# MLP weight units of one row tile by 1,024 columns in place of two row tiles by 512 columns

## The chip, the cores and the metric

The kernel runs on the eight cores of one Trainium2 chip, without any exchange between them: each core computes 128 of the 1,024 sequence rows and reads every weight matrix itself. The metric is the device time of the slowest core in microseconds.

## What is computed

One layer of a streaming encoder in float32: two token mixers merged by gates, a cross attention, and an MLP with squared ReLU, each on RMS-normalized input. The change touches the MLP alone:

```python
D_MODEL = 1024
D_FF = 4 * D_MODEL
...
        hn = rmsnorm(h, norm_mlp_g[l])
        h = h + jnp.square(jax.nn.relu(hn @ w_ff1[l])) @ w_ff2[l]
    return rmsnorm(h, final_norm_g)
```

For a core's 128 rows that is 128x1024 times w_ff1 (1024x4096, "up"), then 128x4096 times w_ff2 (4096x1024, "down"): 33.6 MB of weights.

## The kernel before

**Units.** All weights of the program are cut into 170 units of 128x1024 floats (512 KB), listed in `UNITS` in the order of their use; the last 64 are the MLP's. A unit is `(matrix, row, column, row tiles)`: with two row tiles, each of the 128 partitions gets two pieces of 512 floats (2 KB) from memory, one from each tile of 128 rows. `w_ff1` has rows of 16 KB, `w_ff2` of 4 KB.

**The path of a unit.** SP issues its load into a raw slot (`w_raw`, line 700). ACT rounds it to `w_hi` (line 1236), DVE subtracts to get `w_lo` (line 1594), and TensorE (PE) makes three float32r products, hi times hi, hi times lo and lo times hi (`product`, lines 854 to 856), for each of its 128x512 halves: six matmuls per unit. The raw slot is free again when DVE has taken `w_lo`; the split slot (`w_hi`, `w_lo`) when PE has read the unit. In the MLP a unit cycles through 14 raw slots and 8 split slots. These tables (`RAW`, `SPLIT`) are computed from the order of the steps.

**The order.** It is written out by hand, once in `_schedule` (which numbers PE's steps and places their PSUM banks) and once for each engine's queue. Each engine runs its queue in order. `high_for(step)` on ACT and `split_for(step)` on DVE put in, ahead of an instruction that belongs to a step, the splits of all units that the step needs and some more (up to 5 more on ACT at an "up" or 3 more on DVE, 4 at a transpose on ACT); a split is held back only where its slot would come free after that step.

**The MLP before.** "Up" has eight blocks of 512 hidden columns. Blocks 0 and 1 run interleaved (`two`), the others one at a time, four units each, one PSUM bank each. When block i is done, ACT takes it out of the bank with ReLU (line 1549) and squares it (line 1551) into `ff_natural`, which holds two blocks; PE transposes it (line 879) after the four units of block i+1; ACT and DVE split the transposed block into `ff_t_hi` and `ff_t_lo`. "Down" then runs 16 units for output columns 0 to 511 and 16 units for columns 512 to 1023. When the first half is done, DVE adds it to the residual, GpSimd multiplies it by the final gain and ACT sums its squares, beside the second half's products. After the last product come the second half's add (line 2017), the sum of squares, the root on GpSimd, the scaling and the store.

Of the kernel before, what the change touches and what calls it, by code (L numbers as in the profile page):

```python
# [27 lines left out]
ACT = mybir.ActivationFunctionType  # L28
# [3 lines left out]
P = 128  # L32
S = 1024
D = 1024
KT = D // P
# [69 lines left out]

def _place(what, bank=None, high=False):
    if bank is None:
        bank = _turn[0] % 4
        _turn[0] += 1
    BANK[what] = (bank, _fills[bank], _highs[bank])  # L110
    _fills[bank] += 1
    _highs[bank] += high
# [23 lines left out]
def _schedule():  # L136
# [44 lines left out]
    _pair("up", "w_ff1")  # L181
    for i in range(2, D_FF // HALF):
        wide(("up", i), "w_ff1", 0, i * HALF)
    for i in range(2):
        wide(("down", i), "w_ff2", 0, i * HALF, D_FF // (2 * P))
# [166 lines left out]
    two("up", {1: lambda: _transposes("h mlp", 1)})  # L352
    _transposes("ff", 0)
    for i in range(2, D_FF // HALF):
        _place(("up", i))
        linear("up", i)
        _transposes("ff", i - 1)
    for i in range(2):
        _place(("down", i))
        linear("down", i, lo=0, hi=4)  # L360
        if i == 0:
            _transposes("ff", D_FF // HALF - 1)
        linear("down", i, lo=4, hi=16)
# [66 lines left out]
def build(nc, t, out):  # L430
    ctx = ExitStack()
    with ctx:
# [407 lines left out]
        def _(pe):  # L840
# [362 lines left out]
            two("up", A0, "h mlp", {1: lambda: h_transposes("h mlp", "co", 1)})  # L1203
            ff_transposes(0)
            for i in range(2, D_FF // HALF):
                half("up", i, A0)
                ff_transposes(i - 1)
            for i in range(2):
                for j in range(16):
                    if i == 0 and j == 4:  # L1210
                        ff_transposes(D_FF // HALF - 1)
                    if i == 0 and j % 2 == 0:
                        wait_taken("ff", j // 2)
                    linear(("down", i), j, FIRST["down", i] + j, FTH, FTL, last=15)
# [3 lines left out]
        def _(act):  # L1218
# [271 lines left out]
            def h_square(name, source, column, i):  # L1490
                high_for(*source, i, 15 if source[0] == "down" else 3)
                act.wait_ge(*in_sbuf(*source, i))
                square((name, i), H[:, i * HALF:(i + 1) * HALF], SQ[:], SS[:, column + i:column + i + 1],
                       scale=D ** -0.5)
# [49 lines left out]
            high_for("up", 0, 3)  # L1544
            act.wait_ge(rstd_ready, NORM["h2"])
            for i in range(D_FF // HALF):
                finished("up", i, 3)
                bank = BANK["up", i][0]
                A(FN[:, i % 2, :], PS[bank], ACT.Relu, scale=RS[:, C_H2:C_H2 + 1]).then_inc(bank_free[bank], 1)
                act.wait_ge(*in_sbuf("up", i))  # L1550
                A(FN[:, i % 2, :], FN[:, i % 2, :], ACT.Square).then_inc(ff_squared, 1)
                if i:
                    ff_high(i - 1)
            ff_high(D_FF // HALF - 1)
            h_square("h3", ("down",), C_H3, 0)
            high_for("down", 1, 15)
# [12 lines left out]
        def _(dve):  # L1569
# [424 lines left out]
            split_for("up", 1, 1)  # L1994
# [6 lines left out]
            split_for("up", 1, 3)  # L2001
            for i in range(2, D_FF // HALF):
                split_for("up", i, 1)
                ff_low(i - 2)
                split_for("up", i, 3)
            ff_low(D_FF // HALF - 2)
            ff_low(D_FF // HALF - 1)
            for i in range(2):
                for j in range(0, 15, 2):
                    split_for("down", i, j)  # L2010
                if i == 0:
                    add_to_h("down", 0, 15)
            finished("down", 1, 15)
# [61 lines left out]
```

## Time and profile before

| | us |
|---|---|
| median of 3 runs | 522.36 |
| the runs | 521.95 to 578.39 |
| the profiled execution | 522.84 |
| its span, slowest core (core 5) | 521.0 |
| spans of the eight cores | 514.7 to 521.0 |

The profile shows one execution on its slowest core, in microseconds from the first instruction to the last. The execution's own time is 1.84 us longer than its span.

### The profile page before, as it was taken

How to read it: one execution, taken by the hardware profiler on the slowest of the kernel's cores; microseconds unless marked ns; L12 is line 12 of the kernel's file. 1: busy time of each engine (PE TensorE's matmuls, PEld its weight loads, DVE VectorE, ACT ScalarE, POOL GpSimd, SP SyncE). 2: the span in 40 equal slices, each digit the busy share in tenths (PEclk: the TensorE clock that was granted, in tenths of full speed). 3: DMA queues.
4: the chain of work that ended last, by engine and by line, in shares of the span. 5: the costliest groups of instructions: out<-in, count | busy, mean ns of one | idle time of the engine just before them, and what ended most of it. 6: DMA issues, size and time to landing. Idle time of an engine off the chain costs nothing.

```text
span 521.0 us, 7266 instructions; the slowest of 8 cores (514.7 to 521.0 us)
## 1 busy us (share of the span) xinstructions
PE 487.2 (94%) x2810; PEld 421.5 (81%) x2810; DVE 368.0 (71%) x463; ACT 285.5 (55%) x423; POOL 84.1 (16%) x64
## 2 busy tenths in 40 slices
PE   0799999999999999999999899999998999999894
PEld 0588878899888998789989797789887878887673
DVE  0789996783457525770189879989785589969694
ACT  1782353331233114842257698676685579987573
POOL 0203331351142512240141100000000010000010
PEclk9999999999999999999999999999999999999999
DMA  6993606542166415483089799999993999999981
GB/s 160 274 318 96 174 29 189 149 147 81 29 175 171 153 42 111 116 225 115 1 201 289 202 314 319 332 298 320 319 282 119 281 310 308 294 326 302 302 285 47
DMA packets 65347, 106.87 MB, mean 205 GB/s; under 512 B 3321, under 2 KB 25210, under 8 KB 65058
## 3 DMA queue, kind: packets, MB, share of 16 engines
q1 hardware_dynamic: 63874, 103.98, 68.4%
q10 hardware_dynamic: 1440, 2.45, 1.4%
q8 instruction: 22, 0.36, 0.3%
q14 instruction: 11, 0.09, 0.0%
HBM read 103.75 MB, written 2.66 MB: 204 GB/s over the span
## 4 chain that ended last, share of the span: by engine, by line
PE 59%; DVE 16%; DMA 8%; issue 6%; ACT 6%; SPq 2%; POOL 1%; POOLq 0%; ACTq 0%; DVEq 0%
PE bank L854 17%; PE bank L856 17%; PE bank L855 16%; DVE w_lo L1594 8%; DMA w_raw<-in_w_ff 6%; PE transpose_banks L879 3%; DMA w_raw<-in_w_in 2%; ACT w_hi L1236 2%; PE bank L940 2%; SPq L707 1%; PE score_banks L925 1%; PE score_banks L924 1%; DVE x_t_squared L1661 1%; DVE x_t_squared L1659 1%; ACT x_t_squared L1267 1%
## 5 line engine op out<-in xcount | busy, mean ns | idle before, releaser
L1594 DVE TENSOR_TENSOR w_lo<-w_raw,w_hi 128x1024 fp32r<-128x1024 f32 x170 | 206.9, 1254 | 27.9 <-POOL w_hi L783 14.0
L1236 ACT ACTIVATE w_hi<-w_raw 128x1024 fp32r<-128x1024 f32 x128 | 129.9, 1053 | 25.7 <-DMA w_raw<-in_w_ff 12.0
L854 PE MATMUL bank<-w_hi,x_t_hi 128*128 128x256 f32 (+1 forms) x288 | 86.8, 301 | 1.1 <-DVE w_lo L1594 1.1
L856 PE MATMUL bank<-w_hi,x_t_lo 128*128 128x256 f32 (+1 forms) x288 | 84.9, 295 | 0.0
L855 PE MATMUL bank<-w_lo,x_t_hi 128*128 128x256 f32 (+1 forms) x288 | 84.9, 295 | 0.0
L783 POOL TENSOR_SCALAR w_hi<-w_raw 128x1024 fp32r<-128x1024 f32 x38 | 47.4, 1256 | 129.3 <-PE bank L856 92.1
L854 PE MATMUL bank<-x_t_hi,w_hi 128*128 128x512 f32 x128 | 52.0, 406 | 16.7 <-DVE x_t_lo L1651 15.5
L854 PEld LDWEIGHTS bank<-w_hi,x_t_hi 128*128 128x128 f32 x288 | 55.1, 191 | 3.5 <-DVE w_lo L1594 1.3
L855 PEld LDWEIGHTS bank<-w_lo,x_t_hi 128*128 128x128 f32 x288 | 55.1, 191 | 1.6 <-issue 0.5
L856 PEld LDWEIGHTS bank<-w_hi,x_t_lo 128*128 128x128 f32 x288 | 55.1, 191 | 1.3
L1731 DVE CUSTOM_DVE_ANT_0 scores<-score_banks,bias_tile 128x1024 f32<-128x1024 f32 x16 | 19.6, 1225 | 51.0 <-PE score_banks L925 50.5
L855 PE MATMUL bank<-x_t_lo,w_hi 128*128 128x512 f32 x128 | 50.8, 397 | 0.0
L856 PE MATMUL bank<-x_t_hi,w_lo 128*128 128x512 f32 x128 | 50.7, 396 | 0.0
L854 PE MATMUL bank<-w_hi,act_t_hi 128*128 128x512 f32 (+1 forms) x120 | 47.4, 395 | 1.1 <-DVE act_t_lo L1916 0.8
L1298 ACT ACTIVATE values<-bank,rstd 128x256 f32<-128x256 f32 x32 | 13.3, 471 | 61.4 <-PE bank L856 60.8
L856 PE MATMUL bank<-w_hi,act_t_lo 128*128 128x512 f32 (+1 forms) x120 | 46.0, 383 | 0.0
L855 PE MATMUL bank<-w_lo,act_t_hi 128*128 128x512 f32 (+1 forms) x120 | 45.9, 383 | 0.0
L854 PEld LDWEIGHTS bank<-x_t_hi,w_hi 128*128 128x128 f32 x128 | 24.6, 192 | 22.8 <-DVE w_lo L1594 15.5
L1304 ACT ACTIVATE scores<-scores,neg_max 128x1024 f32<-128x1024 f32 x16 | 18.4, 1153 | 28.4 <-DVE neg_max L1731 28.4
L827 POOL TENSOR_TENSOR rstd<-variance,lambda_parts 128x1 f32<-128x1 f32 (+1 forms) x4 | 6.0, 1490 | 166.5 <-DVE variance L1628 150.8
L1286 ACT ACTIVATE keys_hi_lo<-bank 64x512 fp32r<-64x512 f32 x16 | 9.5, 591 | 39.8 <-DVE bank L1685 39.8
L856 PEld LDWEIGHTS bank<-x_t_hi,w_lo 128*128 128x128 f32 x128 | 24.6, 192 | 5.4
(213 smaller groups left out, 947.1 us busy)
## 6 DMA issues: line engine op xcount, KB each, us to landing
w_raw<-in_w_ff SPq DMA_DIRECT2D x64, 512.0 KB, 13.3
w_raw<-in_w_in SPq DMA_DIRECT2D x32, 512.0 KB, 10.6
w_raw<-in_w_gate SPq DMA_DIRECT2D x16, 512.0 KB, 11.2
w_raw<-in_w_ckv SPq DMA_DIRECT2D x16, 512.0 KB, 14.1
x_t<-in_x_keys_t SPq DMA_DIRECT2D x8, 512.0 KB, 12.6
bias_tile<-row_scratch SPq DMA_DIRECT2D x8, 512.0 KB, 6.0
w_raw<-in_w_b_proj SPq DMA_DIRECT2D x8, 512.0 KB, 12.6
w_raw<-in_w_a_proj SPq DMA_DIRECT2D x8, 512.0 KB, 13.0
```

Source lines behind the costliest of these rows:

```text
L783: nc.gpsimd.tensor_scalar(WH[slot][:], WR[RAW[u][0]][:], 1.0, 1.0, ALU.mult, ALU.mult).then_inc(w_hi, 1)
L854: mm(acc, ah, bh, start=start, stop=False)
L855: mm(acc, ah, bl, start=False, stop=False)
L856: return mm(acc, al, bh, start=False, stop=stop)
L879: ins = nc.tensor.transpose(bank[:, c:c + n], tile, IDN[0:n, 0:n])
L940: ins = mm(acc[:, 0:P], AT[:, i, :], VS[:, 2 * i + h % 2, :], start=(i == 0), stop=(i == ST - 1))
L1236: A(WH[slot][:], WR[RAW[high][0]][:], ACT.Copy).then_inc(w_hi_act, 1)
L1286: A(KS[0:DH, 0, r], PS[half][0:DH, :], ACT.Copy)
L1298: ins = A(VS[:, 2 * n:2 * n + 2, :], tiles(PS[BANK["v", pair, j][0]])[:, 2 * i:2 * i + 2, :], ACT.Copy, scale=RS[:, C_X + n:C_X + n + 1])
L1304: A(PM[:, m, :], PM[:, m, :], ACT.Exp, scale=-1.0, bias=NM[:, h % 2, m:m + 1], accum_out=LS[:, h, m:m + 1]).then_inc(exp_done, 1)
L1594: V.tensor_tensor(WL[slot][:], WR[RAW[split][0]][:], WH[slot][:].bitcast(F32), ALU.subtract).then_inc(w_lo, 1)
L1731: signal_free(V.tensor_tensor_reduce(out=PM[:, m, :], in0=SC[:, :], in1=BT[:], scale=-(DH ** -0.5), scalar=3e38, op0=ALU.add, op1=ALU.min, ...
```

## The change

The MLP's 64 units are cut as one row tile by 1,024 columns: each partition gets one piece of 4 KB. A unit stays 512 KB and stays 128x1024 in SBUF. "Up" runs in four groups `g` of eight units; a unit feeds both blocks 2g and 2g+1, which sit in two banks and are done together at the group's end. Their transposes come after the second and the fourth unit of the next group. "Down" runs 28 units for both output halves at once, in two banks; the last four units are read twice, first all four for half 0, then all four for half 1.

```diff
+def _rows(name, matrix, col, count):
+    FIRST[name] = len(UNITS)
+    for k in range(count):
+        UNIT[name, k] = len(UNITS)
+        UNITS.append((matrix, k * P, col, 1))
...
-    _pair("up", "w_ff1")
-    for i in range(2, D_FF // HALF):
-        wide(("up", i), "w_ff1", 0, i * HALF)
-    for i in range(2):
-        wide(("down", i), "w_ff2", 0, i * HALF, D_FF // (2 * P))
+    for g in range(D_FF // D):
+        _rows(("up", g), "w_ff1", g * D, KT)
+    _rows(("down",), "w_ff2", 0, D_FF // P)
...
-            two("up", A0, "h mlp", {1: lambda: h_transposes("h mlp", "co", 1)})
-            ff_transposes(0)
-            for i in range(2, D_FF // HALF):
-                half("up", i, A0)
-                ff_transposes(i - 1)
-            for i in range(2):
-                for j in range(16):
-                    if i == 0 and j == 4:
-                        ff_transposes(D_FF // HALF - 1)
...
-                    linear(("down", i), j, FIRST["down", i] + j, FTH, FTL, last=15)
+            def both(name, k, banks, a, wh, wl, stop, halves=range(2)):
+                for i in halves:
+                    acc = fill((name, banks + i)) if k == 0 else PS[BANK[name, banks + i][0]]
+                    c = slice(i * HALF, (i + 1) * HALF)
+                    ins = product(acc, a[0][:, k, :], a[1][:, k, :], wh[:, 0, c], wl[:, 0, c], k == 0, k == stop)
+                ins.then_inc(tensor_done, 1)
+            for g in range(D_FF // D):
+                for k in range(KT):
...
+                    both("up", k, 2 * g, A0, *unit(UNIT[("up", g), k]), KT - 1)
+                    if g == 0 and k == 1:
+                        h_transposes("h mlp", "co", 1)
+                    if g and k in (1, 3):
+                        ff_transposes(2 * g - 2 + k // 2)
+            for k in range(D_FF // P - 4):
...
+                both("down", k, 0, (FTH, FTL), *unit(UNIT[("down",), k]), None)
+                if k in (1, 3):
+                    ff_transposes(D_FF // HALF - 2 + k // 2)
+            for i in range(2):
+                for k in range(D_FF // P - 4, D_FF // P):
+                    both("down", k, 0, (FTH, FTL), *unit(UNIT[("down",), k]), D_FF // P - 1, halves=(i,))
...
+            for g in range(D_FF // D):
+                for i in (2 * g, 2 * g + 1):
+                    finished("up", g, KT - 1)
+                    bank = BANK["up", i][0]
+                    A(FN[:, i % 2, :], PS[bank], ACT.Relu, scale=RS[:, C_H2:C_H2 + 1]).then_inc(bank_free[bank], 1)
+                    act.wait_ge(*in_sbuf("up", i))
+                    A(FN[:, i % 2, :], FN[:, i % 2, :], ACT.Square).then_inc(ff_squared, 1)
+                for i in (2 * g, 2 * g + 1):
+                    ff_high(i)
```

On SP every MLP load changes its shape, and none its place. Two loads of `w_ff1`, before and then after (the line number moves from 700 to 712):

```order
L700 DMA w_raw_105<-in_w_ff 128x2x512
L700 DMA w_raw_161<-in_w_ff 128x2x512
...
L712 DMA w_raw_105<-in_w_ff 128x1024
L712 DMA w_raw_161<-in_w_ff 128x1024
```

The number and order of SP's 195 instructions, and the slots they load into, are the same. On ACT, the stretch around one ReLU in the middle of "up", before; `bank1` to `bank3` are the blocks' PSUM banks and `w_hi_8` and the like the split slots:

```order
L1236 ACTIVATE w_hi_10_129<-w_raw_16_171 128x1024
L1549 ACTIVATE ff_natural_97<-bank1,rstd_146 128x512
L1551 ACTIVATE ff_natural_97<-ff_natural_97 128x512
L1309 ACTIVATE ff_t_hi_98<-transpose_banks 128x512
L1236 ACTIVATE w_hi_11_131<-w_raw_17_172 128x1024
L1236 ACTIVATE w_hi_2_111<-w_raw_8_163 128x1024
L1236 ACTIVATE w_hi_0_109<-w_raw_9_164 128x1024
L1236 ACTIVATE w_hi_3_112<-w_raw_4_159 128x1024
L1549 ACTIVATE ff_natural_97<-bank2,rstd_146 128x512
```

The same place on ACT after the change, from the end of the second group (its blocks are in `bank0` and `bank1`):

```order
L1263 ACTIVATE w_hi_10_129<-w_raw_16_171 128x1024
L1577 ACTIVATE ff_natural_97<-bank0,rstd_146 128x512
L1579 ACTIVATE ff_natural_97<-ff_natural_97 128x512
L1577 ACTIVATE ff_natural_97<-bank1,rstd_146 128x512
L1579 ACTIVATE ff_natural_97<-ff_natural_97 128x512
L1263 ACTIVATE w_hi_11_131<-w_raw_17_172 128x1024
L1336 ACTIVATE ff_t_hi_98<-transpose_banks 128x512
L1263 ACTIVATE w_hi_2_111<-w_raw_8_163 128x1024
L1263 ACTIVATE w_hi_0_109<-w_raw_9_164 128x1024
L1336 ACTIVATE ff_t_hi_98<-transpose_banks 128x512
L1263 ACTIVATE w_hi_3_112<-w_raw_4_159 128x1024
```

Before, each four splits stand between two ReLUs. Now both ReLUs of a group stand together, one split between the second square and the first `ff_t_hi`, two more ahead of the second, and five between it and the next ReLU. On PE, the hi-times-hi and following products at the very end, before (the last two units, both into `bank3`):

```order
L854 MATMUL bank3<-w_hi_2_111,ff_t_hi_98 128x512
L855 MATMUL bank3<-w_lo_2_115,ff_t_hi_98 128x512
L856 MATMUL bank3<-w_hi_2_111,ff_t_lo_99 128x512
...
L854 MATMUL bank3<-w_hi_0_109,ff_t_hi_98 128x512
L855 MATMUL bank3<-w_lo_0_113,ff_t_hi_98 128x512
L856 MATMUL bank3<-w_hi_0_109,ff_t_lo_99 128x512
```

And after (the last unit, in split slot 0, for half 0 in `bank2`, then the four last units for half 1 in `bank3`, of which the first and the last are shown):

```order
L866 MATMUL bank2<-w_hi_0_109,ff_t_hi_98 128x512
L867 MATMUL bank2<-w_lo_0_113,ff_t_hi_98 128x512
L868 MATMUL bank2<-w_hi_0_109,ff_t_lo_99 128x512
L866 MATMUL bank3<-w_hi_10_129,ff_t_hi_98 128x512
...
L868 MATMUL bank3<-w_hi_0_109,ff_t_lo_99 128x512
```

The last unit is now followed by twelve products of half 1. In total PE has the same matmuls and the same transposes, and ACT, DVE and GpSimd have the same instructions, of the same shapes.

## Rows read from the trace of the kernel before

**Rows 1.** The page: its head, then busy time by engine.

```profile
span 521.0 us, 7266 instructions; the slowest of 8 cores (514.7 to 521.0 us)
...
PE 487.2 (94%) x2810; PEld 421.5 (81%) x2810; DVE 368.0 (71%) x463; ACT 285.5 (55%) x423; POOL 84.1 (16%) x64
```

**Rows 2.** Span and mean granted clock of core 7.

```profile
core 7: 518.8 us, clock 0.995
```

**Rows 3.** Stretches of core 5: length, busy by engine, PEclk, DMA share, GB/s.

```profile
395.00:407.00 12.00, 10.12 (x52) 8.24 (x51) 6.10 (x7) 6.19 (x9) 0.00 (x0) 1.00 0.36 82
410.00:460.00 50.00, 49.20 (x231) 39.87 (x230) 45.57 (x47) 43.88 (x57) 1.46 (x1) 1.00 1.00 309
460.00:500.00 40.00, 37.76 (x167) 29.51 (x166) 31.08 (x29) 28.94 (x33) 2.20 (x1) 1.00 1.00 310
```

**Rows 4.** The chain that ended last, core 5: start, us, what.

```profile
450.83 14.96 DMA w_raw<-in_w_ff
...
475.93 16.61 DMA w_raw<-in_w_ff
```

**Rows 5.** Order of time, core 5: ACT's last split, then DVE's last six.

```profile
509.69 1.06 ACT L1236 ACTIVATE w_hi<-w_raw 128x1024 fp32r<-128x1024 f32 x1 [0.21 <-DMA w_raw<-in_w_ff]
...
504.35 7.67 DVE L1594 TENSOR_TENSOR w_lo<-w_raw,w_hi 128x1024 fp32r<-128x1024 f32 x6 [0.38 <-ACT w_hi L1236]
```

**Rows 6.** Order of time, PE of core 5: the MLP's first and last matmul.

```profile
418.61 0.50 PE L854 MATMUL bank<-w_hi,act_t_hi 128*128 128x512 f32 x1 [0.78 <-DVE act_t_lo L1916]
...
513.80 0.39 PE L856 MATMUL bank<-w_hi,ff_t_lo 128*128 128x512 f32 x1
```

**Rows 7.** The same for core 7, with the third from last.

```profile
420.09 0.49 PE L854 MATMUL bank<-w_hi,act_t_hi 128*128 128x512 f32 x1 [0.77 <-DVE act_t_lo L1916]
...
511.12 0.39 PE L854 MATMUL bank<-w_hi,ff_t_hi 128*128 128x512 f32 x1
...
511.57 0.39 PE L856 MATMUL bank<-w_hi,ff_t_lo 128*128 128x512 f32 x1
```

**Rows 8.** DMA queue, core 5, 410 to 500: packets, MB, share of 16 engines.

```profile
q1 hardware_dynamic: 14419, 27.80, 99.9%
```

**Rows 9.** The same, core 0, 162 to 165, with packet sizes.

```profile
DMA packets 279, 1.02 MB, mean 339 GB/s; under 512 B 31, under 2 KB 31, under 8 KB 279
...
q1 hardware_dynamic: 279, 1.02, 99.7%
```

**Rows 10.** The same, core 7, 163 to 166.

```profile
q1 hardware_dynamic: 242, 0.86, 88.5%
```

**Rows 11.** The same, core 5, 277 to 283.

```profile
DMA packets 1627, 1.76 MB, mean 294 GB/s; under 512 B 53, under 2 KB 1583, under 8 KB 1625
...
q1 hardware_dynamic: 1625, 1.74, 99.8%
```

**Rows 12.** The same, core 5, 262 to 266, the load of the bias tile.

```profile
q1 hardware_dynamic: 140, 0.62, 99.6%
```

**Rows 13.** Order of time, ACT of core 5: two successive blocks of "up".

```profile
442.83 0.68 ACT L1549 ACTIVATE ff_natural<-bank,rstd 128x512 f32<-128x512 f32 x1
443.54 0.63 ACT L1551 ACTIVATE ff_natural<-ff_natural 128x512 f32<-128x512 f32 x1
...
448.35 0.67 ACT L1549 ACTIVATE ff_natural<-bank,rstd 128x512 f32<-128x512 f32 x1
```

**Rows 14.** The chain that ended last: PE's transposes after two successive blocks.

```profile
436.24 0.44 PE transpose_banks L879 x4
...
442.17 0.44 PE transpose_banks L879 x4
```

**Rows 15.** Order of time, core 5: gain of half 0, add of half 1.

```profile
495.56 2.20 POOL L835 TENSOR_TENSOR natural<-residual,final_gain 128x512 f32<-128x512 f32 x1 [66.95 <-DVE residual L1948]
...
514.23 0.76 DVE L2017 TENSOR_TENSOR residual<-bank,residual 128x256 f32<-128x256 f32 x2 [2.21 <-PE bank L856]
515.89 0.16 DVE L1628 TENSOR_TENSOR variance<-sum_squares 128x1 f32<-128x1 f32 x1 [0.44 <-ACT h_squared L1252]
```

More of the change, by code:

```diff
@@ L351, in _schedule @@
                6: lambda: _transposes("h mlp", 0)}, (4, 5))
-    two("up", {1: lambda: _transposes("h mlp", 1)})
-    _transposes("ff", 0)
-    for i in range(2, D_FF // HALF):
-        _place(("up", i))
-        linear("up", i)
-        _transposes("ff", i - 1)
+    for g in range(D_FF // D):
+        for i in range(2):
+            _place(("up", 2 * g + i))
+        for k in range(KT):
+            _step("up", g, k, units=[UNIT[("up", g), k]])
+            if g == 0 and k == 1:
+                _transposes("h mlp", 1)
+            if g and k in (1, 3):
+                _transposes("ff", 2 * g - 2 + k // 2)
     for i in range(2):
         _place(("down", i))
[L360 to L363, printed above, removed]
+    for k in range(D_FF // P - 4):
+        _step("down", k, units=[UNIT[("down",), k]])
+        if k in (1, 3):
+            _transposes("ff", D_FF // HALF - 2 + k // 2)
+    for i in range(2):
+        for k in range(D_FF // P - 4, D_FF // P):
+            _step("down", i, k, units=[UNIT[("down",), k]])
 _schedule()
@@ L1490, in h_square @@
             def h_square(name, source, column, i):
-                high_for(*source, i, 15 if source[0] == "down" else 3)
+                high_for(*source, i, D_FF // P - 1 if source[0] == "down" else 3)
                 act.wait_ge(*in_sbuf(*source, i))
@@ L1542, in ff_high @@
                 columns_high(FTH[:, 4 * i:4 * i + 4, :], "ff", i)
-            high_for("up", 0, 3)
+            high_for("up", 0, KT - 1)
             act.wait_ge(rstd_ready, NORM["h2"])
[L1546 to L1554, printed above, removed]
+            for g in range(D_FF // D):
+                for i in (2 * g, 2 * g + 1):
[6 more added lines that the diff above has]
+                    ff_high(i)
             h_square("h3", ("down",), C_H3, 0)
-            high_for("down", 1, 15)
+            high_for("down", 1, D_FF // P - 1)
             for i in range(1, 3):
@@ L1993, in _ @@
                 scaled_low(0, "h mlp", i)
-            split_for("up", 1, 1)
+            split_for("up", 0, 3)
             variance_of_h("h2", C_H2)
@@ L1999, in ff_low @@
                 columns_low(FTH[:, ks, :], FTL[:, ks, :], "ff", i)
[L2001 to L2007, printed above, removed]
-            for i in range(2):
[L2009 to L2013, printed above, removed]
+            split_for("up", 0, KT - 1)
+            for g in range(1, D_FF // D):
+                for i in range(2):
+                    split_for("up", g, 2 * i + 1)
+                    ff_low(2 * g - 2 + i)
+                split_for("up", g, KT - 1)
+            for i in range(2):
+                split_for("down", 2 * i + 1)
+                ff_low(D_FF // HALF - 2 + i)
+            for k in range(5, D_FF // P - 4, 2):
+                split_for("down", k)
+            for k in range(D_FF // P - 4, D_FF // P):
+                split_for("down", 0, k)
+            add_to_h("down", 0, D_FF // P - 1)
+            finished("down", 1, D_FF // P - 1)
             dve.wait_ge(final_gain_loaded, 16)
```

14 lines of the change are left out of this document (11 added, 3 removed).

## Prediction

> **What bounds the kernel now.** I read the page's head first: PE is busy for 94% of the span [rows 1], which suggests a kernel bound by PE throughout. By stretches this is not so. From 395 to 407 us the DMA engines move only 82 GB/s: the raw slots are full. From 410 on they are busy without a gap (share 1.00) at 309 and then 310 GB/s, to 500 [rows 3]. In the first of these stretches PE is busy for 49.2 of 50 us, in the second for 37.8 of 40: it first lives on what had been loaded ahead, then starves. The chain that ended last says the same, with two long pieces of `w_ff` loads at 450.8 and 475.9 [rows 4]. So the MLP on core 5 is bound by its loads from about 475 us on.
>
> The end of the loads sets the end of the kernel. ACT's last split starts at 509.7, waiting for its load, DVE's last ends at 504.35 + 7.67 = 512.0 [rows 5], PE's last matmul ends at 513.8 + 0.4 = 514.2 [rows 6]. Behind that come 521.0 - 514.2 = 6.8 us of norm and store.
>
> How far could it fall without the wait? Core 7 starts its MLP at 420.09 and ends it at 511.57 + 0.39 = 511.96: 91.9 us [rows 7]. Matmuls start 0.225 us apart there (two from 511.12 to 511.57), so 384 of them are 86.4 us, and nine sets of transposes at 0.44 us [rows 14] another 4.0: 90.4 of the 91.9 are work. Core 7 is bound by PE almost throughout. Core 5, which starts at 418.61, would end at 418.6 + 91.9 = 510.5 if its loads were always there: it loses 3.7 us to them. Core 7's span is 518.8 [rows 2], so taking all load waits away can save 521.0 - 518.8 = 2.2 us and no more. This bounds the gain, however fast the loads become.
>
> **What the change does to the loads.** The same 64 units of 524,288 bytes go in the same order into the same slots; only the pieces grow from 2 to 4 KB. Now: 27.80 MB in 0.999 x 90 us is 309 GB/s [rows 8], or 1.70 us per unit. What 4-KB pieces cost in the MLP no row shows. The nearest are whole rows of 4 KB, of the memory tokens: on core 0, 1.02 MB in 0.997 x 3 us, 341 GB/s [rows 9], 1.54 us per unit; its 248 packets above 2 KB make up all of it. On core 7, 0.86 MB in 0.885 x 3 us, 324 GB/s [rows 10], 1.62 us. Call the saving per unit s: 0.16 by the one, 0.08 by the other. In the other direction stands a stretch of mostly 1-KB pieces with one load of 4-KB rows among them: 1.74 MB in 0.998 x 6 us, 291 GB/s [rows 11], 1.80 us, s = -0.10. The far end is the bias tile: its 4-KB pieces move at 0.62/(0.996 x 4) = 156 GB/s [rows 12]. But its 128 rows overlap and all lie in one stretch of 4.6 KB of memory, which no two pieces of the weights do, so I leave it out of the range and keep it as the mechanism of a rival. I take s = 0.08, the more cautious of the two rows that carry 4-KB pieces of disjoint memory.
>
> 53 units are moved from 410 to 500 (27.80 / 0.524), so the last landing moves by 53s, or 4.2 us, earlier: from 509.7 to 505.4. What lands before 407 waits for slots anyway and gains nothing.
>
> The Trainium skill (DMA: Bandwidth & Descriptors, Why small descriptors are slow) puts a fixed cost of about three bus cycles on each packet, beside one cycle per 32 bytes: 67 cycles for 2 KB, 131 for 4 KB. An estimate from that page is a saving of 2.2%, half of what I take, and the sum by it would be 53 x 0.038 = 2 us, with core 5 ending near 513.6 in place of 514.2. The 324 and 341 GB/s [rows 9, 10] speak for more than that.
>
> **What it does to the tail.** Before, PE's last unit of six matmuls starts at 513.8 - 5 x 0.225 = 512.7, 0.7 us after the last split. Now three matmuls finish half 0 and twelve follow for half 1: 15 x 0.225 = 3.4 us, plus 0.2 for the last one's end. With the loads as before, core 5's PE would end at 512.0 + 3.6 = 515.6 in place of 514.2: +1.4 us. With the loads earlier it ends at the later of 515.6 - 53s and the PE bound: s = 0.08 gives 511.4. On core 7, whose slack is larger, the bound of 511.96 holds. So above s = (515.6 - 512.0)/53 = 0.07, core 7 decides; below s = 1.4/53 = 0.026 the change loses.
>
> Half 0's closing work had the whole second half of "down" as cover; now it has twelve matmuls, 2.7 us. DVE's add 0.7 and GpSimd's gain 2.2 [rows 15] end about 0.2 us after PE. The next thing GpSimd must do waits for the variance, ready 1.9 us after PE's end (515.9 plus 0.2 against 514.2) [rows 15]. Cost nothing, with 1.7 us to spare. Without that cover it would be the 2.2 us.
>
> **What it does in "up".** PE's matmuls, its weight loads and its waits for `w_lo` are as many as before. ACT's two ReLUs now stand together at a group's end. A unit takes PE (5.93 - 0.44)/4 = 1.37 us between two transposes [rows 14]. The first transposes come two units later, 2.7 us; they need one ReLU and one square, 0.68 + 0.63 and hand-overs [rows 13], 1.4 us. That leaves 1.3 us of slack, where there were four units before. Behind the ReLUs, on ACT's queue, five splits in a row must fit before the next ReLU. Two blocks take ACT 2 x 5.52 = 11.0 us (442.83 to 448.35) [rows 13], two blocks of PE 2 x 5.93 = 11.9 (436.24 to 442.17) [rows 14]. It fits: cost nothing, with 0.9 us per group and the 1.3 us to spare. ACT's wait for the group's end holds up its splits, and DVE's behind them, but five units ahead are split by then, 6.9 us of PE. DVE's two `ff_t_lo` per group keep their place between splits. SP is moved past nothing.
>
> **The sum.** The slowest core becomes core 7 with 518.8 in place of 521.0: -2.2 us on the execution of 522.84, 520.6. That execution lies 0.5 us above the median of 522.36, so I give 520.2 as the new median.
>
> **Rivals.** (1) *The loads are no faster.* If the rate is set by what the memory gives eight cores together, the pieces' size changes little: for this speaks that the stretch of mostly 1-KB pieces is only 6% below the 2-KB one [rows 8, 11]. With s from 0 to 0.03, here 0.015, core 5 ends at 515.6 - 0.8 = 514.8: +0.6, or 522.9. The Trainium skill (HBM Reference, Specifications) puts the share of a core at about 358 GB/s while both cores of a pair read; the 309 measured here stands below it, which speaks against this rival.
>
> (2) *The loads get slower*, the other side. Mechanism: neighbouring partitions now read memory that lies close together, in "down" one closed stretch of 512 KB per unit, as the bias tile does in the extreme [rows 12], and DMA engines meet in the same part of it. It starts to cost at s below 0.026; at the s = -0.10 of [rows 11] core 5 ends at 515.6 + 5.3 = 520.9, +6.7 us: 529.1. Against it: the memory tokens are just such a closed stretch, and ran at 324 and 341. For a loss above 2% (532.8) s must reach -0.17, 1.87 us per unit or 281 GB/s.
>
> (3) *ACT comes too late at the group's end.* Before a group's ReLU ACT splits the next group's first five units, so it waits for the fifth to land. If that load comes late, the ReLU waits, PE stands at the transposes, and as PE is the bound the time isn't given back. For it: core 5's PE begins to starve in the stretch from 460, in which "up" ends [rows 3]. Against it: with s = 0.08 the loads are 4 us earlier at the end. I price it at one unit of PE, 1.4 us, on the bound: 520.2 + 1.4 = 521.6.
>
> (4) *The change doesn't shape the loads as it says.* DMA would cut a 4-KB row into the same packets as before. Then only the tail is left: s = 0, +1.4, 523.8.
>
> **How the numbers follow.** The forecast, PE as the bound (519 to 521.2): 0.50. Rivals 1 and 4 (521.5 to 524): 0.20. Rival 2 (524 to 533, rarely above): 0.13. Rival 3 (521 to 523): 0.12. Below 519, by something not seen here: 0.05. The range from 518.4 to 526.5 takes in the first, second and fourth of these and a third of rival 2, and leaves out some 0.13. A change of under 2%, 10.4 us, is about what a measurement of this kernel can't tell from none. Faster by more is excluded by core 7's PE bound, but for the unseen: 0.01. Slower by more needs the upper end of rival 2: 0.04.
>
> **What would show it.** In the changed kernel's profile: the rate from 410 to 500 at 320 GB/s or more and fewer packets of 4 KB for the same bytes; ACT's waits for `w_ff` (the `<-DMA` on its splits) gone or under 5 us; core 5's PE ends by 511.5 and core 7's near 512; the first PE wait for `ff_squared` absent. A DMA rate at or under 309 makes me wrong on the sign, an idle PE ahead of the `ff_natural` transposes makes rival 3 right, and GpSimd's gain ending after the variance shows the tail's cover gone.

## The result and the profile after

| | before | after |
|---|---|---|
| median, us | 522.75 (9 runs) | 521.49 (9 runs) |
| the runs | 521.95 to 578.39 | 519.98 to 578.69 |
| ratio of the undisturbed runs | | 0.9977 [0.9967, 0.9987] |
| the profiled execution, its span | 522.84, 521.0 (core 5) | 520.89, 519.1 (core 0) |

The changed kernel is 1.3 us faster by the medians, 1.2 us by the ratio (0.7 to 1.7 by its interval). The forecast was 520.2 us, 2.2 us less than before: the sign is right, the size is 0.9 us too large. In some executions, whatever the kernel, the cores of a die run at a lower granted clock and the time is some per cent longer; ratios compare the executions without this, medians take in all. On a second chip, where the kernel before took 525.93 us, the ratio was 0.9961 [0.994, 0.9983], which is 2.1 us by the ratio (e15).

The page of after: its head, busy time by engine, packets and the main queue.

```profile
span 519.1 us, 7260 instructions; the slowest of 8 cores (513.5 to 519.1 us)
...
PE 486.5 (94%) x2810; PEld 421.3 (81%) x2810; DVE 367.2 (71%) x463; ACT 285.4 (55%) x423; POOL 82.7 (16%) x64
...
DMA packets 57155, 106.87 MB, mean 206 GB/s; under 512 B 3321, under 2 KB 25210, under 8 KB 56866
```

As many matmuls as before [rows 1], and 57,155 packets in place of 65,347 for the same bytes: the pieces did grow. Core 0 was the slowest in this execution, core 5 (514.7) was not; which core is last changes from one execution to the next. So no core is followed from before to after here, but stretches of equal work.

The stretches of core 0 after, as in [rows 3]: length, busy by engine, PEclk, DMA share, GB/s.

```profile
410.00:460.00 50.00, 49.21 (x231) 39.88 (x230) 43.47 (x46) 43.89 (x56) 1.46 (x1) 1.00 1.00 308
460.00:500.00 40.00, 40.00 (x184) 33.10 (x182) 34.78 (x31) 31.50 (x34) 0.00 (x0) 1.00 1.00 337
```

From 460 to 500 PE is busy for all 40.00 us, where core 5 of before had 37.76. But the rate rose only there, to 337 GB/s; from 410 to 460 it is 308, as the 309 of before. The boundary is that between the two matrices: counted in bytes back from the last load, the 32 units of "down" begin at 451 on core 2 of before and at 454 on core 2 of after. So core 2, "up" (412 to 450) and "down" (455 to 500), before and then after:

```profile
412.00:450.00 38.00, 37.22 (x175) 30.29 (x175) 35.12 (x37) 33.19 (x44) 1.46 (x1) 1.00 1.01 329
455.00:500.00 45.00, 44.39 (x198) 35.37 (x197) 36.63 (x34) 33.93 (x39) 2.23 (x1) 1.00 1.01 316
```

```profile
412.00:450.00 38.00, 37.23 (x175) 30.33 (x174) 33.70 (x37) 32.34 (x42) 1.46 (x1) 1.00 0.99 297
455.00:500.00 45.00, 45.00 (x207) 37.24 (x206) 39.02 (x36) 37.01 (x42) 0.00 (x0) 1.00 1.01 344
```

On this core a unit of "down" now takes 0.524/0.344 = 1.52 us in place of 0.524/0.316 = 1.66: s = 0.14. In "up" it takes 1.76 in place of 1.59: s = -0.17. The gain in "down" is not this core's alone: the four cores whose DMA engines are busy throughout "down" (0, 2, 4, 7) have 339 to 346 GB/s, where the eight cores before had 310 to 328. (The other four have 298 to 323 at DMA shares of 0.89 to 0.96: their slots are full.) The loss in "up" does not hold core by core. Four cores are slower in "up" than before and four faster; core 6, before and then after:

```profile
412.00:450.00 38.00, 37.23 (x175) 30.33 (x175) 35.67 (x38) 34.15 (x45) 1.46 (x1) 1.00 0.96 295
```

```profile
412.00:450.00 38.00, 37.23 (x175) 30.35 (x174) 34.52 (x37) 34.07 (x44) 1.46 (x1) 1.00 0.99 323
```

The mean of the eight cores in this stretch is 317 GB/s before and 311 after. Other runs on chips at full clock agree: with the old "up" 311 to 319 (e9, e13, e14), with the new one 296 to 313 (e3, e10, e11, e15), on average some 3% less, s near -0.05. So the change made the loads of `w_ff2` clearly faster, and those of `w_ff1` on average slightly slower.

PE of after: the MLP's first and last matmul on core 0, then on core 7; as [rows 6, 7].

```profile
418.56 0.50 PE L866 MATMUL bank<-w_hi,act_t_hi 128*128 128x512 f32 x1 [0.77 <-DVE act_t_lo L1943]
...
511.60 0.39 PE L868 MATMUL bank<-w_hi,ff_t_lo 128*128 128x512 f32 x1
```

```profile
419.03 0.51 PE L866 MATMUL bank<-w_hi,act_t_hi 128*128 128x512 f32 x1 [0.77 <-DVE act_t_lo L1943]
...
510.41 0.39 PE L868 MATMUL bank<-w_hi,ff_t_lo 128*128 128x512 f32 x1
```

Core 7's MLP takes 91.8 us, and by the same two rows so do cores 1 to 6. In the kernel before the eight cores took 91.9 to 95.6. Seven of eight have reached the PE bound; core 0, at 93.4 us, still waits for loads, and it is the core that ends last. In the profile of e15, the same kernel, it is again so: six MLPs take 91.8, those of cores 3 and 5 take 92.6 and 93.2, and core 5 ends last. ACT's waits for loads on core 5 before and on core 0 after, 410 to 519: total us, times, longest.

```profile
ACT w_hi L1236 <- DMA w_raw<-in_w_ff: 12.0, 22, 2.3
```

```profile
ACT w_hi L1263 <- DMA w_raw<-in_w_ff: 8.1, 18, 1.1
```

DVE of after, core 0, at the end: the last three `w_lo`, the add of half 0, the variance; then GpSimd's gain.

```profile
504.56 3.68 DVE L1621 TENSOR_TENSOR w_lo<-w_raw,w_hi 128x1024 fp32r<-128x1024 f32 x3
509.29 0.69 DVE L1975 TENSOR_TENSOR residual<-bank,residual 128x512 f32<-128x512 f32 x1 [1.05 <-PE bank L868]
...
513.70 0.16 DVE L1655 TENSOR_TENSOR variance<-sum_squares 128x1 f32<-128x1 f32 x1 [0.44 <-ACT h_squared L1279]
```

```profile
510.06 1.29 POOL L847 TENSOR_TENSOR natural<-residual,final_gain 128x512 f32<-128x512 f32 x1 [81.49 <-DVE residual L1975]
```

The last `w_lo` ends at 508.24, PE at 511.99: 3.75 us, where the prediction worked out 3.6. GpSimd ends at 511.35, 2.4 us before the variance: half 0's closing stayed hidden.

ACT of after, core 0, at a group's end in "up".

```profile
442.17 0.69 ACT L1577 ACTIVATE ff_natural<-bank,rstd 128x512 f32<-128x512 f32 x1
...
454.01 0.69 ACT L1577 ACTIVATE ff_natural<-bank,rstd 128x512 f32<-128x512 f32 x1 [0.16 <-PE bank L868]
```

A group lasts 454.01 - 442.17 = 11.84 us, PE's pace, and the second ReLU waits for PE, not PE for it.

### The profile page after: what moved, and what is told of

The parts are those of the page before. It is cut to its first block, busy times and chain, and to the rows that moved or that the text cites. A ratio compares the mean times of both kernels' runs of the same rounds, so it can differ in the third digit from the quotient of the medians.

```text
span 519.1 us, 7260 instructions; the slowest of 8 cores (513.5 to 519.1 us)
## 1 busy us (share of the span) xinstructions
PE 486.5 (94%) x2810; PEld 421.3 (81%) x2810; DVE 367.2 (71%) x463; ACT 285.4 (55%) x423; POOL 82.7 (16%) x64
## 2 busy tenths in 40 slices
DMA packets 57155, 106.87 MB, mean 206 GB/s; under 512 B 3321, under 2 KB 25210, under 8 KB 56866
## 4 chain that ended last, share of the span: by engine, by line
PE 61%; DVE 17%; DMA 9%; ACT 6%; issue 3%; SPq 2%; POOL 1%; POOLq 0%; ACTq 0%; DVEq 0%
PE bank L866 18%; PE bank L868 17%; PE bank L867 17%; DVE w_lo L1621 9%; DMA w_raw<-in_w_ff 7%; PE transpose_banks L891 3%; DMA w_raw<-in_w_in 2%; ACT w_hi L1263 2%; PE bank L952 2%; SPq L719 2%; PE score_banks L937 1%; PE score_banks L936 1%; DVE x_t_squared L1688 1%; DVE x_t_squared L1686 1%; ACT x_t_squared L1294 1%
```

## The experiments

The kernel before was timed beside each; ratios are to it. "MLP" is PE's time from the first MLP matmul to the end of the last. Four runs (e5 to e8) fell on a chip on which every kernel, the one before too (541.93 us), ran at a lower granted clock; their times say nothing, the rates in their traces do.

**What the pieces bring and what the order costs (e1).** The order of the changed kernel, but each unit in 2-KB pieces:

```diff
-    sp.dma_start(unit_view(WR[slot], u), src.rearrange("(k p) n -> p k n", p=P))
+    sp.dma_start(WR[slot][:].rearrange("p (h n) -> p h n", h=2)[:, ::-1, :],
+                 src.rearrange("p (h n) -> p h n", h=2))
...
+    w = slice((1 - i) * HALF, (2 - i) * HALF)    # the half's columns in the slot
```

> The changed kernel with its MLP loads cut into 2-KB pieces again: each row of 1,024 columns is written to its raw slot with the two halves exchanged, so that DMA can't join them, and PE reads them exchanged. Same units, same order, same bytes. Theory A (the gain is the rate of 4-KB pieces): the rate from 410 to 500 us falls back to 305 to 312 GB/s and the tail's cost is all that is left, 1.4 us above the kernel before, ratio 1.001 to 1.004. Rival B (the gain is the order: units consumed row by row in two banks): the time of the changed kernel, ratio 0.997 to 0.999, at whatever rate.

523.9 us, ratio 1.0023 [1.0006, 1.0041]: slower than before. Its eight MLPs took 93.1 to 97.2 us. Core 4, "up" and "down":

```profile
412.00:450.00 38.00, 37.21 (x174) 29.98 (x173) 33.53 (x36) 32.34 (x43) 1.46 (x1) 1.00 0.98 293
455.00:500.00 45.00, 45.00 (x208) 37.15 (x207) 37.87 (x35) 35.63 (x42) 0.00 (x0) 1.00 1.00 316
```

"Down" is back at the 316 of before (315 to 321 on all eight cores), and the kernel loses 1.2 us in place of gaining 1.2. So with this order the gain hangs on the pieces, and it is in "down" that they change the rate. "Up" has 303 GB/s in the mean of eight cores, no faster than the 311 of the changed kernel: what is slow there is not the piece but what both forms share, that a unit is 128 rows by 4 KB in place of 256 rows by 2 KB. The order by itself costs, by that and by the longer tail.

**What the waits for loads are worth (e2, e4).** A quarter of the MLP's loads is left out, so that these units are computed with the weights of the unit ahead, in the changed kernel (e2) and in the kernel before (e4):

```diff
+def _reused(u):
+    return UNITS[u][0] in ("w_ff1", "w_ff2") and u % 4 == 1
...
+                    if _reused(u):
+                        continue
```

> The changed kernel with 16 of the 64 MLP loads left out: each fourth unit is split from the raw slot of the unit ahead of it, so its weights are the wrong ones; every split, matmul and wait on the engines stays. No core can then wait for a load. Theory A (PE bounds all cores after the change, and the rest of my miss is how much the cores' start of the MLP differs between executions): within 0.4 us of the changed kernel, ratio 0.996 to 0.998 to the kernel before. Rival C (the slowest core still starves in many executions and pays the longer tail): 1 us or more faster than the changed kernel, ratio 0.993 to 0.9955.

> The kernel before with the same 16 of 64 MLP loads left out (each fourth unit split from the raw slot ahead of it, wrong weights, all else kept). It shows what load waits cost the kernel before, without any change of order. Theory A: all of them are worth what my bound said, 2.2 us, and the order costs nothing, so it is equal to the changed kernel with fewer loads: ratio 0.995 to 0.998. Rival D (the new order costs PE time in up, at the transposes): this one is 0.5 us or more faster than the changed kernel with fewer loads.

e2: 520.95 us, 0.9966 [0.9949, 0.9982]. e4: 520.76 us, 0.9965 [0.9948, 0.9982]. In both, every core's MLP takes 91.7 to 91.9 us. First and last MLP matmul of e4's slowest core, core 6:

```profile
420.42 0.50 PE L866 MATMUL bank<-w_hi,act_t_hi 128*128 128x512 f32 x1 [0.78 <-DVE act_t_lo L1928]
...
511.93 0.39 PE L868 MATMUL bank<-w_hi,ff_t_lo 128*128 128x512 f32 x1
```

So all the load waits of the kernel before are worth 0.0035 x 522.5 = 1.8 us; the interval, 0.9 to 2.7, takes in the 2.2 of the prediction. With loads always there the two orders take PE the same time within 0.2 us. The changed kernel leaves some 0.6 us of waits in place (0.9977 against 0.9966), though these two intervals overlap. The profiles give as much: if the core that ends last had an MLP of 91.8, the next one would end the execution, 0.6 us earlier in after (518.5 for 519.1) and 0.4 in e15 (520.4 for 520.8). Without waits the slowest core is the one that starts its MLP last, here at 420.4.

**The tail (e3).** Only the last two units are read twice:

```diff
-            for k in range(D_FF // P - 4):
+            for k in range(D_FF // P - 2):
```

> The changed kernel with two in place of four units read twice at the end, so that after the last unit's half 0 only six matmuls of half 1 follow, not twelve. On a core that waits for its last load this is 2 x 3 x 0.225 = 1.35 us less; on one bound by PE nothing; half 0's closing work then ends 1.5 us after PE and is still hidden by the variance at 1.9. Theory A: the time of the changed kernel within 0.3 us, ratio 0.997 to 0.998. Rival C: up to 1.3 us faster, ratio near 0.9955. If GpSimd's gain is not hidden, slower by up to 1 us.

521.18 us, 0.9968 [0.9949, 0.9986]; all MLPs at 91.7 to 91.8. The ratio is lower than the 0.9977 of the changed kernel, but not separable from it.

**Neighbouring rows or rows 16 KB apart (e5, e6, e12).** Loads of "up" from closed stretches of `w_ff2` (e5, e12), or loads of "down" from `w_ff1` (e6):

```diff
+                    if matrix == "w_ff1":                                   # e5, e12
+                        matrix, row, col = "w_ff2", 4 * (col // D) * P * 2 + row, 0
```
```diff
+                    if matrix == "w_ff2":                                   # e6
+                        matrix, row, col = "w_ff1", row % D, row // D * D
```

> The changed kernel with all 64 MLP units read from w_ff2 (the wrong weights for up): every unit is a closed stretch of 512 KB, 128 rows of 4 KB one behind the other. Theory E (the 4-KB pieces are faster only where they are neighbours in memory; rows of w_ff1, 16 KB apart, gain nothing): the first part of up, 412 to 445 us, rises from about 305 GB/s to the 335 to 340 of down. Rival F (the early stretch is slower for another reason, such as what the eight cores load at that time): it stays at 300 to 315 GB/s. The time is that of the changed kernel within 0.5 us by either, since PE bounds it.

> The opposite of the last one: all 64 MLP units are read from w_ff1 (wrong weights for down), 4-KB pieces 16 KB apart. Theory E: down's stretch from 470 to 500 us falls from 335 to 343 GB/s to 300 to 315, and the slowest core starves again and pays the tail: 1 to 2 us above the changed kernel, ratio 1.000 to 1.003 to the kernel before. Rival F: down keeps its rate, and the time is the changed kernel's, ratio 0.998.

> All 64 units read from w_ff2 (wrong weights for up), once more for the same reason. Theory E: up's rate from 412 to 445 us is 330 GB/s or more where the changed kernel has some 305, and the time is that of the run with fewer loads, ratio 0.9965, since no core starves. Rival F: the rate stays at 300 to 315.

e5: 542.53 us, 1.0004 [0.9966, 1.0041]; e6: 541.56, no ratio; e12, on another chip: 521.54, 0.9972 [0.9956, 0.9989]. Core 2 of e5, then of e6, on the same chip (the stages come later there, "down" near 458 and 460, so that the second row of each holds some us of "up"):

```profile
412.00:450.00 38.00, 37.03 (x166) 30.20 (x167) 28.95 (x33) 26.73 (x37) 1.46 (x1) 0.92 0.94 316
455.00:500.00 45.00, 45.00 (x193) 37.41 (x192) 37.07 (x36) 38.63 (x47) 0.00 (x0) 0.86 0.99 325
```

```profile
412.00:450.00 38.00, 36.32 (x158) 29.39 (x159) 27.43 (x32) 25.21 (x35) 1.46 (x1) 0.89 0.98 299
455.00:500.00 45.00, 45.00 (x194) 37.43 (x193) 38.05 (x37) 39.30 (x48) 0.00 (x0) 0.87 1.00 316
```

With 4-KB pieces everywhere, a closed stretch gives the higher rate in both stages: 316 against 299 and 325 against 316, and so on seven of the eight cores in the first row and on all eight in the second. In e12, core 2, it is 321 in "up" against 297 in the changed kernel (319 against 311 in the mean of eight), and all MLPs come to 91.7 to 91.8. So where the rows of a unit lie is a cause; it is not the whole difference between the stages. These runs exchange the matrix together with the distance of its rows, so that it is the distance and not something else about the matrix is likely, not shown.

**"Up" alone and "down" alone (e7, e9, e10, e13).** e10 has the new "up" and the old "down"; e7, e9 and e13 the reverse:

```diff
-            for g in range(D_FF // D):
-                for k in range(KT):
-                    both("up", k, 2 * g, A0, *unit(UNIT[("up", g), k]), KT - 1)
+            two("up", A0, "h mlp", {1: lambda: h_transposes("h mlp", "co", 1)})
+            ff_transposes(0)
+            for i in range(2, D_FF // HALF):
+                half("up", i, A0)
+                ff_transposes(i - 1)
```

> The change in down alone: up as in the kernel before (2-KB pieces, one block at a time), down in units of one row tile by 1,024 columns, the last four read twice. Theory E: all of the gain comes from here, ratio 0.997 to 0.998, as the changed kernel. Rival F (pieces of 4 KB help wherever they are): about half of the gain, ratio 0.9985 to 1.000.

> The change in down alone, once more, since on the chip of the first try every kernel, the one before too, had a lower granted clock and the intervals were too wide. Theory E (only neighbouring 4-KB pieces are faster): all of the gain, ratio 0.997 to 0.998. Rival F (4-KB pieces help everywhere): about half, 0.9985 to 1.000.

> The change in up alone: up in units of one row tile by 1,024 columns in two banks, down as before (two row tiles by 512 columns, half 0 first, then half 1, no unit read twice). Theory E: nothing gained and nothing lost, ratio 0.999 to 1.001, with the loads of up at the rate of the kernel before. Rival F: half of the gain, 0.9985, and no tail to pay, so even 0.9975. Rival D (the blocks in pairs cost PE time at the transposes): 1.001 or more.

> "Up" as in the kernel before (2-KB pieces, one block at a time), "down" as in the changed kernel. Theory A (the gain of the change is earned in "down" alone, where a unit is one closed stretch of memory): ratio to the kernel before 0.996 to 0.9985, the same as the changed kernel's within 0.001; MLP between 91.7 and 92 us on at least five cores. Rival (both stages are needed, since the loads of "up" fill the slots from which the start of "down" lives): 0.999 to 1.001, three or more cores above 92.5 us.

e7: 542.28, no ratio. e10: 529.47, 0.999 [0.9972, 1.0009]: "up" alone brings nothing measurable; its core 2 has 305 GB/s in "up" and 317 in "down". "Down" alone is no gain either: e9 526.88 us, 1.0034 [0.9993, 1.0075]; e13 528.54 us, 1.0023 [0.9988, 1.0057]. Yet in e9 its rates are good in both stages: 325 in "up", where the changed kernel had 297, and 333 in "down", where the kernel before had 316. Core 2 of e9:

```profile
412.00:450.00 38.00, 37.23 (x175) 30.30 (x174) 35.09 (x37) 33.16 (x44) 1.46 (x1) 1.00 1.01 325
455.00:500.00 45.00, 45.00 (x206) 37.00 (x205) 36.92 (x34) 34.85 (x39) 0.00 (x0) 1.00 0.99 333
```

In e13's profile four of eight MLPs are at 91.8 us and the others at 92.1 to 94.3; e9's are at 91.7 to 94.7. The quickest executions of e13 (522.87 to 523.46) are as quick as the changed kernel's on that chip (522.21 to 523.19, e15). So the theory of e13, that "down" alone earns the gain, falls on the time. In 12 of 31 otherwise undisturbed executions of e9, e13 and e14 one core ended at 526 to 531 us, its clock at 0.986 to 0.993; among 47 of the kernel before beside them there was none past 525.2. Among 15 of the changed kernel there was none past 526 either, but one (e15, 526.29 us) had a core that ended at 524.5, 3.7 us after the next, at a clock of 0.986.

**Both beside the changed kernel on one chip (e14, e15).** e14 is e13 with the tail of e3; e15 is the changed kernel.

> As e13, but only the last two units of "down" are read twice in place of four, so that six matmuls in place of twelve follow the last split. Theory A (a core that still starves at the end pays the longer tail): 0.2 to 0.8 us below e13, ratio 0.9955 to 0.9975. Rival (no core that sets the span is bound by its last load): equal to e13 within 0.0005.

> The changed kernel once more, beside e13 and e14 on the same chip. Theory A: ratio 0.9967 to 0.9987 as in its first measurement. Rival (the first measurement's gain was the chip's and the hour's): within 0.0005 of 1.000.

e14: 527.24 us, 0.9994 [0.9958, 1.0029], again with late cores. e15: 523.53 us (522.21 to 526.29), 0.9961 [0.994, 0.9983].

**The late core (e16, e17).**

> The kernel of e13 once more, one look. In half of its timed executions one core ended 4 to 8 us after the others, at a granted clock of 0.986 to 0.991 in place of 0.992 to 0.998; none of its three profiles shows such a core. Theory H (the clock falls to its lower level for 5 to 10 us within the MLP, behind a wait of PE for loads): if such a core is caught, its clock falls in a stretch between 410 and 510, behind an idle stretch of PE. Rival (it falls ahead of the MLP, at the hand-over to it between 395 and 410): the MLP of that core starts 4 us or more after the others'. If none is caught, the span is 519 to 522 and it stays open.

> The same kernel, a second look, with the expectations of e16.

e16 caught none (521.8 at most). e17 caught one: core 0 ended at 527.4. (Four other cores of that execution ran at clocks of 0.93 to 0.94, hence its 546.19 us; core 1 ended at 518.5.) Core 0's MLP starts at 420.7 and takes 99.8 us. The waits of its PE from 395, PE at the longest of them, then the stretches:

```profile
PE bank L864 <- DVE w_lo L1615: 4.3, 3, 3.1
```

```profile
477.51 0.79 PE L864 MATMUL bank<-w_hi,ff_t_hi 128*128 128x512 f32 x1 [3.12 <-DVE w_lo L1615]
478.10 0.63 PE L865 MATMUL bank<-w_lo,ff_t_hi 128*128 128x512 f32 x1
```

```profile
476.00:478.00 2.00, 0.49 (x1) 0.49 (x2) 2.00 (x3) 2.00 (x3) 0.00 (x0) 0.67 0.97 344
478.00:480.00 2.00, 2.00 (x6) 1.52 (x6) 2.00 (x3) 0.43 (x1) 0.00 (x0) 0.50 1.01 342
480.00:482.00 2.00, 2.00 (x9) 1.60 (x8) 2.00 (x3) 0.68 (x2) 0.00 (x0) 0.50 0.99 303
482.00:484.00 2.00, 2.00 (x7) 1.61 (x6) 1.75 (x2) 2.00 (x3) 0.00 (x0) 0.62 1.02 354
484.00:486.00 2.00, 2.00 (x10) 1.61 (x10) 2.00 (x3) 2.00 (x3) 0.00 (x0) 1.00 1.02 342
```

PE stands for 3.12 us, until 477.51. Towards the end of that wait its clock falls to 1.2 GHz (0.50), and it is back at 1.00 in the stretch from 484; a matmul takes 0.63 us in place of 0.39. The lower clock lasts 2 x (0.33 + 0.50 + 0.50 + 0.38)/0.50 = 6.8 us, from 476.7 on. The first 0.8 us of it lie in the wait, the other 6.0 cost half, 3.0 us; with the 4.3 us of waits it is 7.3 of the 8.0 us by which this MLP is over 91.8. Theory H holds in this execution. Why PE stands, the queues of ACT and DVE tell:

```profile
472.82 1.06 ACT L1257 ACTIVATE w_hi<-w_raw 128x1024 fp32r<-128x1024 f32 x1 [0.57 <-DMA w_raw<-in_w_ff]
473.78 0.67 ACT L1570 ACTIVATE ff_natural<-bank,rstd 128x512 f32<-128x512 f32 x1
...
475.02 0.58 ACT L1330 ACTIVATE ff_t_hi<-transpose_banks 128x512 fp32r<-128x512 f32 x1
```

```profile
475.63 0.69 DVE L1656 TENSOR_TENSOR ff_t_lo<-transpose_banks,ff_t_hi 128x512 fp32r<-128x512 f32 x1 [3.19 <-ACT ff_t_hi L1330]
476.24 4.62 DVE L1615 TENSOR_TENSOR w_lo<-w_raw,w_hi 128x1024 fp32r<-128x1024 f32 x4
```

PE had finished the last block of "up" at 468.8, but ACT takes it at 473.78, behind splits that wait for their loads (the last for 0.57 us). `ff_t_hi` of the block before, transposed at 468.68, comes behind that; DVE's `ff_t_lo` waits 3.19 us for it, and the `w_lo` that PE needs, whose `w_hi` was ready at 473.88, stands behind `ff_t_lo` in DVE's queue. A late load of a unit that is not yet needed thus holds up one that is. This is the mechanism of rival 3, seen in one execution of a kernel with the old "up". What sets the kernels apart stays open. The changed kernel's queues are of the same kind; e1, which has its order at the lower rates, had no late core in 10 executions, and the changed kernel has the one of e15, which was not profiled. That the pairs of blocks protect them is not shown either: the kernel before has no pairs, later loads, and no late core in 47.

**An earlier start (e8, e11).** One split less ahead of the MLP's transposes (with the tail of e3), since the last core to start sets the end:

```diff
-SPLIT_AHEAD = {..., "h mlp": 3, ...}
+SPLIT_AHEAD = {..., "h mlp": 2, ...}
```

> The changed kernel with two units read twice at the end, and with DVE allowed one unit less ahead of the MLP input's transposes (SPLIT_AHEAD of h mlp 2 for 3): one w_lo split of 1.15 us leaves the chain from the cross attention's last matmul to the MLP's first, and stands behind it. Theory A (PE bounds every core from the MLP's first matmul on, so what brings that matmul forward moves the end): the MLP starts 1.1 us earlier on every core and the time falls by 0.5 to 1.1 us against the run with two units, ratio 0.9945 to 0.996. Rival C (loads still bound the end on the slowest core): no change, ratio 0.997.

> Two units read twice at the end, and one unit less split by DVE ahead of the MLP input's transposes, once more for the same reason. Theory A (PE bounds every core from the MLP's first matmul on): the MLP starts 1.1 us earlier and the time falls by 0.5 to 1.1 us against the changed kernel with two units at the end, ratio 0.9945 to 0.996. Rival C (loads still bound the end): no change, 0.997.

e8: 542.48 us, 0.9984 [0.9922, 1.0045]. e11: 522.5 us, 0.9997 [0.998, 1.0013]: my expectation failed. DVE of e11, core 2, then of e3, core 2:

```profile
415.19 0.69 DVE L1975 TENSOR_TENSOR residual<-score_banks,residual 128x512 f32<-128x512 f32 x1 [0.85 <-PE score_banks L868]
416.99 0.69 DVE L1935 TENSOR_TENSOR scaled_t<-transpose_banks,columns 128x512 f32<-128x512 f32 x1 [1.11 <-PE transpose_banks L891]
```

```profile
414.63 0.69 DVE L1975 TENSOR_TENSOR residual<-score_banks,residual 128x512 f32<-128x512 f32 x1 [0.85 <-PE score_banks L868]
415.24 1.22 DVE L1621 TENSOR_TENSOR w_lo<-w_raw,w_hi 128x1024 fp32r<-128x1024 f32 x1
416.43 0.69 DVE L1935 TENSOR_TENSOR scaled_t<-transpose_banks,columns 128x512 f32<-128x512 f32 x1
```

The split stood in a gap of 1.11 us in which DVE waits for PE's transposes anyway. From the add to `scaled_t` it is 1.80 us in both; and PE then misses the postponed `w_lo` for 0.9 us, every MLP takes 92.9 to 93.0.

## Why the prediction missed

The step that failed is a term of the sum: "the slowest core becomes core 7", -2.2 us, and with it the 0.5 us taken off for the median. In place of -2.2 the runs showed -1.2 us (0.9977, 0.7 to 1.7 us). The mechanism under it came out: the loads of the MLP got faster and most cores came to PE's bound.

**What bounds it: right.** The MLP was bound by loads on most cores, and PE's bound of 91.9 us was right to 0.1 us, in the changed kernel (91.8 on seven cores) and with a quarter of the loads gone (e2, e4).

**That the last core is one at PE's bound: the step that failed.** In both profiles of the changed kernel the core that ends last still waits for loads, with MLPs of 93.4 and 93.2 us. That leaves some 0.6 us of the load waits in place.

**The bound's worth: a little too large.** "Taking all load waits away can save 2.2 us" was measured as 1.8 (e4), with an interval that takes in 2.2. As a time it held: 520.6 was worked out, and e4 and e2 have 520.76 and 520.95. But the 2.2 was counted from one execution, 522.84, which lay above the later medians (522.75 and 522.54), and rested on core 7 of it, which started its MLP at 420.1 [rows 7]; the last core to start does so at 420.4 in e4, 420.9 in e2 and 421.7 in e15.

**s, the saving per unit: near in the sum, wrong in its parts.** I put 0.08 us on all 53 units. On core 2 it is 0.14 in "down" and -0.17 in "up"; over all cores it is at most 0.14 in the one and on average near -0.05 in the other. In the sum this came out near 0.07, partly by luck. Core 0 of after starts its MLP at 418.56, core 5 of before at 418.61; its last split starts at 505.9 in place of 509.7, 3.8 us earlier and not 4.2. By the prediction's own formula 53 x 0.07 = 3.7 gives an end of PE at 515.6 - 3.7 = 511.9, and 511.99 was measured. 0.07 is the value that the prediction named as the least with which the PE bound decides, so the choice of 0.08 left no slack. The rows of the memory tokens [rows 9, 10] have neighbouring rows, as "down" has; "up" has rows 16 KB apart, and I took the one value for both, though [rows 11] and [rows 12] had shown that pieces alone do not set a rate. The estimate of 2.2% by the Trainium skill (DMA: Bandwidth & Descriptors, Why small descriptors are slow) is too small for "down", (1.66 - 1.52)/1.66 = 8% on core 2, and has the wrong sign for the change of "up" as a whole, where the shape of a unit changed with its pieces.

**The tail: right, and paid.** 3.75 us against 3.6 worked out, closing hidden. Core 0's last load is not early enough for it: 93.4 us, 1.6 too many, which e3 (six matmuls fewer behind the last split, no core above 91.8) and e2 do not have. Which part of the remaining 0.6 us is the tail's is not settled, as the intervals overlap.

**The correction by the median: wrong.** I subtracted 0.5 us because the profiled execution lay above a median of three runs, 522.36. Over 9 and 35 runs the median was 522.75 and 522.54. Without the correction the forecast was 520.6 us, and with 1.8 in place of 2.2, 521.0. The rest to 521.49 is the part that was not reached.

**Its signs.** The rate from 410 to 500 is 321 GB/s on core 0 (0.56 x 308 + 0.44 x 337), just over the 320 asked for, and the packets are fewer. ACT's waits for loads fell from 12.0 to 8.1 us, not under 5, and the core that started as core 5 did ends PE at 511.99, not by 511.5. These two signs failed, as the size did.

**Rivals.** 521.49 us by itself lies just outside the band of the forecast (519 to 521.2), inside that of rival 3 (521 to 523) and at the edge of that of rivals 1 and 4 (521.5 to 524). The profile excludes 1 and 4, by the rate and the packets; e1 is rival 4 made by hand: forecast at +1.4, measured +1.2. Rival 2 came in part: I had placed it in "down", whose units are closed stretches, and found it, small in the mean, in "up", whose units are not; the gain in "down" outweighed it. Rival 3 did not come in the two profiles of the changed kernel, but it is real: it took 8 us from a core of e17 (99.8 - 91.8), not the 1.4 at which I priced it, because several units were held up and the stall also brought the lower clock.

## What to carry to other kernels

Where loads bind, price a new shape of transfer by what a whole unit covers in memory, each matrix for itself: larger pieces helped where the unit became one closed stretch and not where its rows lay 16 KB apart. Read a rate on all cores before you call it faster or slower. The worth of a removed wait ends at the last core to start, so take that from several executions, and don't correct by a median of three. In queues in order, an instruction that frees the consumer should not stand behind splits of units that are needed later: in one execution a late load so turned into a stall, and 4.3 us of stalls cost 7.3 with the clock.

## What the runs showed of the hardware

With the same 4-KB pieces and all DMA engines busy, core 2 moved 297 GB/s from `w_ff1` and 344 from `w_ff2`, core 7 307 and 346. Within `w_ff1` the rate swings. Core 2 of after:

```profile
412.00:420.00 8.00, 7.22 (x34) 5.66 (x33) 6.45 (x8) 4.95 (x7) 0.00 (x0) 1.00 0.93 253
420.00:430.00 10.00, 10.00 (x48) 8.11 (x47) 9.27 (x12) 8.95 (x11) 1.46 (x1) 1.00 0.99 292
430.00:440.00 10.00, 10.00 (x49) 8.28 (x48) 9.39 (x10) 9.10 (x12) 0.00 (x0) 1.00 1.03 357
440.00:446.00 6.00, 6.00 (x30) 4.98 (x29) 4.90 (x5) 5.78 (x9) 0.00 (x0) 1.00 0.95 261
```

The same steps stand in e15, on another chip (239, 305, 358, 242 on core 3), and weaker in e1 with 2-KB pieces (269, 276, 332, 251 on core 4). But they do not belong to the addresses alone. Core 3 of after is some 7 us ahead of core 2 and reads the same last 1,024 columns of `w_ff1` from 435 to 446, core 2 from 441 to 453. Core 2, then core 3:

```profile
441.00:453.00 12.00, 12.00 (x59) 9.91 (x58) 10.59 (x11) 11.35 (x16) 0.00 (x0) 1.00 1.01 300
```

```profile
435.00:446.00 11.00, 11.00 (x54) 9.12 (x53) 9.58 (x10) 10.36 (x14) 0.00 (x0) 1.00 1.02 343
```

The same columns came at 300 GB/s on one core and at 343 on the other, in one execution. What the other cores read at that time may be the cause; this stays open.

While PE stood for 3.12 us (e17) its granted clock fell, and it was at 0.50 for 6.8 us; a wait of 1.4 us (core 5 of the kernel before, 460 to 500) left it at 1.00. Ahead of the MLP, between 400 and 405 us, PE waits for 1.9 us on every core read here. On some cores 3.4 us at the lower clock follow, which cost 1.7 us; core 7 of the kernel before, which started its MLP last, then core 5 with the same wait:

```profile
404.00:408.00 4.00, 4.00 (x11) 3.14 (x12) 2.42 (x3) 0.58 (x2) 0.00 (x0) 0.57 0.93 227
```

```profile
404.00:408.00 4.00, 4.00 (x23) 3.51 (x24) 2.42 (x3) 0.68 (x2) 0.00 (x0) 1.00 0.99 204
```

Core 6 of e4, the last to start there, is at 0.50 from 406 to 409. So part of what decides which core starts its MLP last is this clock, not a load.
